# Expert items of a mixture-of-experts block: the gate's weights as four sub-tiles of 256 whole rows, gate before both halves of up

### What does this kernel compute?

```python
def expert_block(args):                      # xb: rows of one expert, D = FF = 1024
    xb, e = args
    gu = jnp.matmul(xb, w_up[e]) + b_up[e]   # w_up[e]: 1024 x 2048
    g, u = gu[:, :D_FF], gu[:, D_FF:]
    g = jnp.minimum(g, SWIGLU_LIMIT)
    u = jnp.clip(u, -SWIGLU_LIMIT, SWIGLU_LIMIT)
    act = (u + 1.0) * (g * jax.nn.sigmoid(SWIGLU_ALPHA * g))
    return jnp.matmul(act, w_down[e]) + b_down[e]
...
return jnp.zeros_like(h).at[row_tok].add(ys * row_w[:, None].astype(ys.dtype))
```

### What does the change do?

The gate's 1024 columns are now read as four sub-tiles of 256 whole rows of the gate's half of w_up (rows of 4 KB instead of 2 KB), as w_down is. The order is gate (both halves together, in banks 0 and 1), up 0, up 1, down. The clamp, the sigmoid and the product of the gate are made once for 1024 columns instead of twice for 512. VectorE's order, the banks and the waits follow. The tail's gate is multiplied as 256 columns at a time (two pieces of 128), its accumulator moves from bank 3 to bank 7, which also holds the tail's result, and so the tail's first product waits for the `tail_y` of the item before. The tail's `hid` is written over `tail_up`.

```diff
--- before.py
+++ after.py
@@ -227,11 +227,13 @@
         splits_after = {k: [N_PROJ + RING + k - 1] if 1 <= k <= 4 else [] for k in range(6)}
 
         def sub_view(buf, m):
-            return buf[:, :, :] if m < 8 else buf.rearrange("p k n -> p (k n)").rearrange("p (k n) -> p k n", k=2)
+            return buf[:, :, :] if 4 <= m < 8 else buf.rearrange("p k n -> p (k n)").rearrange("p (k n) -> p k n", k=2)
 
         def expert_source(e, m):
-            if m < 8:
-                c = (m // 2 % 2) * FF + (m // 4) * NC
+            if m < 4:
+                w = wup[bass.ds(e * D + m * 2 * P, 2 * P), 0:FF]
+            elif m < 8:
+                c = FF + (m // 2 - 2) * NC
                 w = wup[bass.ds(e * D + (m % 2) * HK * P, HK * P), c:c + NC]
             else:
                 w = wdn[bass.ds(e * FF + (m - 8) * 2 * P, 2 * P), :]
@@ -1587,12 +1589,12 @@
         m_tail_tok = sem("m_tail_tok")
         m_tail_y = sem("m_tail_y")
 
-        GATE0, UP0, GATE1, UP1, DOWN = range(5)
-        CHUNK_OF = [GATE0, GATE0, UP0, UP0, GATE1, GATE1, UP1, UP1, DOWN, DOWN, DOWN, DOWN]
-        BANK_OF = [0, 1, 2, 0, 1]
-        BIAS_AT = [0, FF, NC, FF + NC, 2 * FF]
+        GATE, UP0, UP1, DOWN = range(4)
+        CHUNK_OF = [GATE, GATE, GATE, GATE, UP0, UP0, UP1, UP1, DOWN, DOWN, DOWN, DOWN]
+        BANK_OF = [0, 2, 0, 2]
+        BIAS_AT = [0, FF, FF + NC, 2 * FF]
         BIAS_HALF = (2 * FF + D) // 2
-        TAIL_AT = [0, 2, 1, 3]
+        TAIL_AT = [0, 2, 3]
 
         with ExitStack() as st:
             mraw = [raw[slot(m)] for m in range(RING)] + [sb(st, f"mraw{i}", [P, HK, NC]) for i in range(RING, MRING)]
@@ -1611,8 +1613,8 @@
             hid = sb(st, "hid", [P, FF])
             hidT_hi = sb(st, "hidT_hi", [P, KT, P], f32r)
             hidT_lo = sb(st, "hidT_lo", [P, KT, P], f32r)
-            gate_part = sb(st, "gate_part", [P, NC])
-            sigm = sb(st, "sigm", [P, NC])
+            gate_part = sb(st, "gate_part", [P, FF])
+            sigm = sb(st, "sigm", [P, FF])
             up_part = sb(st, "up_part", [P, NC])
             y = sb(st, "y", [P, D])
             rel = sb(st, "rel", [P, TT])
@@ -1627,7 +1629,6 @@
             tail_gate = sb(st, "tail_gate", [P, 2 * P])
             tail_sig = sb(st, "tail_sig", [P, 2 * P])
             tail_up = sb(st, "tail_up", [P, 2 * P])
-            tail_hid = sb(st, "tail_hid", [P, 2 * P])
             tail_hidT = sb(st, "tail_hidT", [P, KT, TAIL])
             tail_y = sb(st, "tail_y", [P, 2 * P])
 
@@ -1650,7 +1651,7 @@
             ACT0, ACT1, TOK0, TOK1 = 2, 3, 4, 5
             found = bank(6)[0:PARTS, 0:P + TAIL]
             perm = bank(6)[:, P + TAIL:P + TAIL + 4].rearrange("p (s c) -> p s c", c=2)
-            tail_acc = bank(3)
+            tail_acc = bank(7)
             tail_down = bank(7)[:, 0:2 * P]
             hid_turn = bank(7)[:, 2 * P:4 * P]
             tok_turn = bank(6)[:, 2 * P:4 * P]
@@ -1775,9 +1776,9 @@
                                 act.wait_ge(m_used, SUBS * j + m + 1)
                                 act.activation(mhi[m % MRING][:, :, :], mraw[m % MRING][:, :, :], ACT.Copy).then_inc(m_hi, 1)
 
-                            def sigmoid(half):
-                                act.wait_ge(m_free, 4 * j + 4 + 2 * half + 1)
-                                act.wait_ge(m_glu, 2 * j + half + 1)
+                            def sigmoid():
+                                act.wait_ge(m_free, 3 * j + 4)
+                                act.wait_ge(m_glu, j + 1)
                                 act.activation(sigm[:, :], gate_part[:, :], ACT.Sigmoid, scale=ALPHA).then_inc(m_sig, 1)
 
                             for s in range(SUBS):
@@ -1795,8 +1796,8 @@
                                     take(TOK1, 4 * j + TOK1, xT_hi, 1)
                                 if not (tail and s == 8):
                                     high(s)
-                                if s in (2, 6):
-                                    sigmoid(s // 4)
+                                if s == 4:
+                                    sigmoid()
                                 if tail and s == 8:
                                     act.wait_ge(m_tail_gate, j + 1)
                                     act.activation(tail_sig[:, :], tail_gate[:, :], ACT.Sigmoid, scale=ALPHA).then_inc(m_tail_sig, 1)
@@ -1806,7 +1807,7 @@
                             act.wait_ge(m_cur, 2 * j + 2)
                             act.wait_ge(m_done, j + 1)
                             for h in range(2):
-                                act.activation(y[:, h * NC:(h + 1) * NC], bank(1 + h), ACT.Copy,
+                                act.activation(y[:, h * NC:(h + 1) * NC], bank(2 + h), ACT.Copy,
                                                scale=gate_cur[:, 0:1]).then_inc(m_y, 1)
                             if tail:
                                 act.wait_ge(m_tail_used, SUBS * (j + 1))
@@ -1848,7 +1849,7 @@
                         dve.tensor_copy(pick[:, :, :], sel[:, bass.ds(e, 1), :].rearrange("p o h -> p (o h)")
                                         .unsqueeze(2).to_broadcast([P, 2, P])).then_inc(m_pick, 1)
 
-                    dve.sem_inc(m_free, 4)
+                    dve.sem_inc(m_free, 3)
                     dve.sem_inc(m_glu, 1)
                     dve.sem_inc(m_act, 1)
                     n = n_items(dve)
@@ -1879,37 +1880,36 @@
                                 dve.tensor_tensor(mlo[m % MRING][:, :, :], mraw[m % MRING][:, :, :],
                                                   mhi[m % MRING][:, :, :].bitcast(f32), ALU.subtract).then_inc(m_lo, 1)
 
-                            def clamp_gate(half):
-                                dve.wait_ge(m_used, SUBS * j + 4 * half + 2 + MRING)
-                                dve.wait_ge(m_act, 2 * j + half + 1)
-                                dve.tensor_scalar(gate_part[:, :], bank(BANK_OF[2 * half]), LIMIT, None,
+                            def clamp_gate():
+                                dve.wait_ge(m_used, SUBS * j + 4 + MRING)
+                                dve.wait_ge(m_act, 2 * j + 1)
+                                dve.tensor_scalar(gate_part[:, :], psum[:, 0:2, :].rearrange("p b n -> p (b n)"), LIMIT, None,
                                                   ALU.min).then_inc(m_free, 1)
 
-                            def glu(half):
-                                dve.wait_ge(m_sig, 2 * j + half + 1)
+                            def glu():
+                                dve.wait_ge(m_sig, j + 1)
                                 dve.tensor_tensor(gate_part[:, :], gate_part[:, :], sigm[:, :], ALU.mult).then_inc(m_glu, 1)
 
                             def up(half):
-                                dve.wait_ge(m_used, SUBS * j + 4 * half + 4 + MRING)
-                                dve.tensor_scalar(up_part[:, :], bank(BANK_OF[2 * half + 1]), LIMIT, -LIMIT,
+                                dve.wait_ge(m_used, SUBS * j + 2 * half + 6 + MRING)
+                                dve.tensor_scalar(up_part[:, :], bank(BANK_OF[UP0 + half]), LIMIT, -LIMIT,
                                                   ALU.min, ALU.max).then_inc(m_free, 1)
-                                dve.wait_ge(m_free, 4 * j + 4 + 2 * half + 2)
-                                dve.wait_ge(m_glu, 2 * j + half + 2)
-                                dve.scalar_tensor_tensor(hid[:, half * NC:(half + 1) * NC], up_part[:, :], 1.0,
-                                                         gate_part[:, :], ALU.add, ALU.mult).then_inc(m_act, 1)
+                                dve.wait_ge(m_free, 3 * j + 5 + half)
+                                dve.wait_ge(m_glu, j + 2)
+                                c = slice(half * NC, (half + 1) * NC)
+                                dve.scalar_tensor_tensor(hid[:, c], up_part[:, :], 1.0, gate_part[:, c],
+                                                         ALU.add, ALU.mult).then_inc(m_act, 1)
 
                             low(0)
                             e1, first1 = of_item(dve, EXPERT, j + 1), of_item(dve, FIRST, j + 1)
                             dve.wait_ge(m_perm, j + 1)
                             one_hot(e1, first1, j + 2)
                             low(1)
-                            clamp_gate(0)
                             low(2)
-                            glu(0)
+                            low(3)
+                            clamp_gate()
                             dve.wait_ge(m_perm, j + 2)
                             take_rows()
-                            low(3)
-                            up(0)
                             dve.wait_ge(m_done, j + 1)
                             dve.wait_ge(m_next, 2 * j + 2)
                             dve.tensor_copy(idx_cur[:, :], idx_next[:, :]).then_inc(m_cur, 1)
@@ -1920,10 +1920,10 @@
                             dve.wait_ge(m_gat, 16 * j + 16)
                             dve.wait_ge(m_gat_tail, 16 * j + 16)
```

(54 more changed lines are left out.)

### What did one profiled run look like?

One profiled execution on the slowest core, in us unless ns is written; L12 is line 12 of the kernel. 1 busy time (PEld: TensorE's weight loads), 2 busy tenths in 40 slices (PEclk: granted clock), 3 DMA queues, 4 the chain that ended last, 5 costly groups with the idle time before them and its releaser, 6 DMA issues.

```text
span 2663.0 us, 44244 instructions
## 1 busy us (share of the span) xinstructions
PE 2467.6 (93%) x15950; PEld 1914.5 (72%) x15951; DVE 1690.4 (63%) x2207; ACT 1262.4 (47%) x1527; POOL 290.4 (11%) x181
## 2 busy tenths in 40 slices
PE   5999999799987988769999999999999999999997
PEld 4877887566665766757777777777777777777775
DVE  5341400154577431867887887779978997788776
ACT  4232311143455010536565555566656665556555
POOL 1000000000000100011111111211111111121211
PEclk9899999797999989579999999999999999999998
DMA  6122311400002413158887887789969996888768
GB/s 200 50 72 84 107 44 48 164 18 17 21 29 99 138 53 104 62 192 325 275 295 257 302 296 271 265 324 360 342 233 371 365 344 219 276 298 317 257 237 280
DMA packets 236564, 533.31 MB, mean 200 GB/s; under 512 B 15115, under 2 KB 33835, under 8 KB 236363
## 3 DMA queue, kind: packets, MB, share of 16 engines
q1 hardware_dynamic: 195328, 455.80, 47.1%
q0 software_dynamic: 18352, 57.95, 8.4%
q10 hardware_dynamic: 22811, 18.58, 2.2%
HBM read 486.71 MB, written 45.57 MB: 200 GB/s over the span
## 4 chain that ended last, share of the span: by engine, by line
PE 34%; DVE 10%; issue 7%; ACT 2%; DMA 2%; DVEq 1%; ACTq 0%; POOL 0%; POOLq 0%; SPq 0%
PE psum L258 8%; PE psum L259 8%; PE psum L260 8%; PE psum L2016 5%; DVE wlo L1879 4%; DVE mlo L1879 2%; PE psum L1970 2%; DMA raw<-w_up_dram 2%; PE psum L1993 1%; ACT mhi L1776 1%; PE psum L2000 1%; DVE gate_part L1885 1%; DVE gate_part L1890 1%; DVE up_part L1894 1%; DVEq L1636 1%
## 5 line engine op out<-in xcount | busy, mean ns | idle before, releaser
L1879 DVE TENSOR_TENSOR wlo<-raw,whi 128x2048 fp32r<-128x2048 f32 x256 | 585.2, 2286 | 120.7 <-ACT whi L1776 118.4
L1776 ACT ACTIVATE whi<-raw 128x2048 fp32r<-128x2048 f32 x256 | 487.3, 1911 | 194.8 <-DMA raw<-w_up_dram 148.4
L1879 DVE TENSOR_TENSOR mlo<-mraw,mhi 128x2048 fp32r<-128x2048 f32 x128 | 292.6, 2286 | 67.2 <-ACT mhi L1776 67.2
L258 PE MATMUL psum<-whi,xT_hi 128*128 128x512 f32 x768 | 310.9, 405 | 0.0
L260 PE MATMUL psum<-whi,xT_lo 128*128 128x512 f32 x768 | 304.8, 397 | 0.0
L259 PE MATMUL psum<-wlo,xT_hi 128*128 128x512 f32 x768 | 304.8, 397 | 0.0
L1776 ACT ACTIVATE mhi<-mraw 128x2048 fp32r<-128x2048 f32 x128 | 241.5, 1912 | 18.9 <-DMA mraw<-w_down_dram 17.9
L258 PE MATMUL psum<-whi,hT_hi 128*128 128x512 f32 (+3 forms) x600 | 237.0, 395 | 1.2 <-PE psum L260 1.2
L259 PE MATMUL psum<-wlo,hT_hi 128*128 128x512 f32 (+3 forms) x600 | 232.2, 387 | 0.0
L260 PE MATMUL psum<-whi,hT_lo 128*128 128x512 f32 (+3 forms) x600 | 232.0, 387 | 0.0
L258 PEld LDWEIGHTS psum<-whi,xT_hi 128*128 128x128 f32 x768 | 145.3, 189 | 39.0 <-issue 8.3
(11 more groups left out here) (284 smaller groups left out, 4699.1 us busy)
## 6 DMA issues: line engine op xcount, KB each, us to landing
raw<-w_up_dram SPq DMA_DIRECT2D x196, 1024.0 KB, 7.4
mraw<-w_up_dram SPq DMA_DIRECT2D x66, 1024.0 KB, 8.3
raw<-w_down_dram SPq DMA_DIRECT2D x64, 1024.0 KB, 7.7
mraw<-w_down_dram SPq DMA_DIRECT2D x64, 1024.0 KB, 6.9
raw<-w_in_dram SPq DMA_DIRECT2D x16, 1024.0 KB, 6.3
gate_d<-stage ACTq DMA_DIRECT2D x32, 256.0 KB
side<-gate_d POOLq DMA_DIRECT2D x32, 256.0 KB, 2.9
xin<-x_dram POOLq DMA_DIRECT2D x8, 512.0 KB, 4.4
```

The lines of the kernel that those rows point to most:

```text
L258: pe.matmul(dst, x_hi, w_hi, start=first, stop=False)
L1776: act.activation(mhi[m % MRING][:, :, :], mraw[m % MRING][:, :, :], ACT.Copy).then_inc(m_hi, 1)
L1879: dve.tensor_tensor(mlo[m % MRING][:, :, :], mraw[m % MRING][:, :, :], mhi[m % MRING][:, :, :].bitcast(f32), ALU.subtract).then_inc(m_lo, 1)
```

### How long did it take before?

| what | value |
|---|---|
| median of 3 executions | 2663.9 us (2659.57 to 2666.63) |
| the profiled execution's own time | 2664.78 us |
| its span in the trace | 2663.0 us |
| TensorE busy | 2467.6 us, 93% |
| weight loads of TensorE | 1914.5 us, 72% |
| VectorE busy | 1690.4 us, 63% |
| ScalarE busy | 1262.4 us, 47% |
| DMA | 533.31 MB, mean 200 GB/s |
| items with a tail / without | 14 / 18, from about 1163 us on |

### What was expected?

TensorE was taken to bound the items, busy 97 to 100% of the time; tail products, the new tail wait and the later copy against VectorE savings and sooner weights summed to about +3 us: 2667 us, range 2653 to 2681 us.

### What happened to the run time?

The edit cost 1.6% of the run time.

The changed kernel took 2706.9 us (median of 4, 2700.31 to 2709.9) against 2664.6 us before, a ratio of 1.0158 with a 95% interval of 1.0134 to 1.0182: 42 us slower. The profiled execution took 2708.5 us, its span is 2706.8 us. The items, from the first one's first bias to the end of the span, took 1545.6 us (from 1161.3 us on) against 1504.1 us (from 1158.9 us on), 41.4 us more.

The account below looks back on a forecast made before the run.

Parts of the forecast that it names:

- the late copy: VectorE's copy of the place rows after four low parts, some 2.2 us later: just fits or costs 0.1 to 0.2 us an item.
- a possible gain: Eight items after one with a tail: 4 KB rows land sooner, half of 43.3 against 39.6 us given back makes 2650 us.
- What the later waits were to give back: TensorE's later wait for the hidden rows gives back some of the place rows' 0.1 to 0.2 us an item.
- The new wait for the tail's result: First tail product waits for tail_y in the shared bank: about 1 us in each of six items, 5 to 6 us.
- Larger rows: Weight loads after an item with a tail: larger rows may let them land a little sooner, 0 to 4 us.
- The gate's clamp and product made once for 1024 columns: VectorE's work up to the hidden rows: saves perhaps 0.15 us an item, 2 to 3 us over 18 items without tail.
- The tail's wider products: TensorE's tail gate, half as many matmuls of twice the width: up to 0.2 us more, 0 to 3 us over 14 items.

### Why was the prediction wrong?

**The forecast was no change, 2667 us with 2653 to 2681 us; the kernel took 2707 us. The main cause is that VectorE now copies the place rows, which TensorE needs in the middle of an item, behind the fourth low part and behind the gate's 1.13 us clamp.** TensorE waited 44.5 us for them instead of 2.8 us. With only that copy moved back behind the third low part the changed kernel took 2681.1 us instead of 2706.9 us, 26 of the 42 us.

**The step that failed: the late copy "just fits or costs 0.1 to 0.2 us an item".** The shift of about 2.2 us was nearly right where an item follows one without a tail (2.3 to 2.5 us). The slack that it was set against, 2.0 us, was read in such an item. In the eight items that follow one with a tail VectorE starts late, since the sub-tiles of their weights are loaded late: in seven of them the trace of before shows no slack at all, TensorE already waited 0.2 to 0.4 us for the place rows. The prediction knew that these items are slow and used it only for a possible gain (it gave all eight 43.3 us; that is the slowest of them, and the seven whose end is marked by a next item take 41.3 to 43.3 us, where an item after one without a tail takes 39.6 us). In the item whose two timelines are compared (0.42 us of waiting before, 4.76 us after) the shift costs the whole 2.2 us, and the trace after adds 0.7 us of a later start and 1.4 us of waiting for the fourth sub-tile's high part. The other waits are short: 0.2 to 0.6 us in 15 of the other items.

**What the later waits were to give back** came back in part. The waits for the low part of the hidden rows fell from 21.9 to 4.6 us, 17.3 of the 41.7 us that the place rows cost more.

**The price was also not only the wait.** A TensorE that has idled 4.8 us comes back at a granted clock of 0.50, 1.2 GHz, so that the sub-tile behind it took 5.2 to 6.1 us instead of 3.4 us, in each of the eight such items. That is 2.2 us for each, 17 us in all; the prediction has no term for it. The kernel before lost about 7 us in the same way: 5 us behind four of its seven waits of 2.4 us, and 2.2 us behind its one wait of 4.8 us for a low part of the weights. So the clock makes some 10 of the 12.5 us by which TensorE is busy longer. With the copy moved back no wait in these items was longer than 1.6 us, and the granted clock was 1.00 in all of them. With the copy moved only ahead of the clamp the waits were still 3.4 to 3.7 us, and the sub-tile behind them took 5.6 us as before that move. The Trainium skill, "TensorE: Matmul & The Clock Gate", section "Part 1: The HAM clock gate", says that the clock has two states, 1.2 and 2.4 GHz, and that the lower one is the default. The windows agree: 0.50 behind the wait, 1.00 ahead of it, with the 0.63 between them a mean over the step.

**The new wait for the tail's result: right in kind, too small.** The forecast was 1 us in each of six items. The kernel before with only that wait added measured 6.3 us in six waits, and 5 us of time (ratio 1.0031, 1.0013 to 1.0050). In the changed kernel it is 10.7 us, as ScalarE gets to the tail's result later: the last gate sub-tile landed 6.05 us after its issue and its predecessor in that place 5.1 us. With ScalarE taking the tail's result ahead of the item's result, and the place rows copied early, the wait was 3.5 us and the kernel took 2677.0 us.

**Larger rows were to bring the weights in sooner, by 0 to 4 us.** They did not. The loads of w_up that hold the gate's sub-tiles landed a median of 7.7 us after the issue, 7.4 us before; the other three groups of weight loads changed by -0.4, 0.1 and 0.3 us, and the DMA engines' share for the weights is 47.1% in both. The Trainium skill, "Perfetto Trace Analysis", section "DMA Optimizations", says that batching small transfers into larger ones, from 2 KB to 4 KB for one, can improve throughput much; in this trace the packets fell by 17% and the gate's loads landed no faster. With the gate's loads split into two of 2 KB rows the kernel took 2700.7 us, not resolved from 2706.9 us.

**The gate's clamp and product made once for 1024 columns were to save VectorE 0.15 us an item, 2 to 3 us in all.** The size was right: 1.13 us each where two of 512 columns take 1.2 us. TensorE's waits do not show the gain. With the place rows copied early, the wait for the hidden rows in an item that follows one without a tail was 0.84 us, and 0.47 us before.

**The tail's wider products, 0 to 3 us: they cost nothing.** An item with a tail that waits for nothing takes 53.3 us from first bias to first bias, and took 53.4 us before.

**What the move of the copy does not give back.** With the place rows early the kernel is still 0.62% slower than before (0.41 to 0.84%). Of that 10.6 us is the wait for the tail's result; 20.0 us are new waits for the gate's clamp and for `hid`, which now come late in the items after a tail; 1.1, 2.2 and 3.8 us are shorter waits for the hidden rows, the place rows and the weights, and TensorE's busy time is 6.5 us shorter, mostly for the clock. These add up to 17 us, and so do the spans (17.3 us). That the late clamp and `hid` are one cause of their own is read from the waits; no run put them back.

**What stays open:** whether rows of 4 KB as such land later than rows of 2 KB, and what else delays the last gate sub-tile. With the loads split the wait for the tail's result was 10.5 us and that for the place rows 44.0 us, and the items took 1545.2 us for 1545.6 us, so no effect of the row size shows; but that run changes the number of transfers as well.

### What carries over to other kernels?

Slack for moving a small job back in an engine's queue must be read in the item where that engine is latest, not in a typical one: a row that says "idle 0.42 us, released by this copy" means there is none. A late job that only trades one wait for an equal one elsewhere is cheap (5 to 7 us here), and the same job behind one more long operation was not. Several short waits are better than one long one of the same sum, if TensorE's clock falls behind the long one: moving the copy back took 8 us off the waits, and 26 us off the time.

### What did the runs show of the hardware?

The changed kernel's eight waits of 4.6 to 5.4 us, and the kernel before's one of 4.8 us, were each followed by a stretch at 1.2 GHz that cost about 2.2 us more. With the copy ahead of the clamp all seven waits of 3.4 to 3.7 us cost about as much, 1.4 to 2.7 us. In the kernel before with the copy late six of seven waits of 2.6 to 2.9 us cost 1.4 to 2.8 us. Of the kernel before's seven waits of 2.4 us only four cost anything (1.0 to 1.3 us). Waits of 1.6 us and less, with the copy moved back, left the granted clock at 1.00. The length of one wait does not settle it alone: one of 2.0 us for the gate's clamp, in the run that takes the tail's result first, was followed by 4.5 us at a granted clock of 0.62, and one of 2.5 us for the tail's result, in the run with the copy ahead of the clamp, was followed by 1.00.

A load with half as many packets of twice the size took the same share of the DMA engines' time.
